# GpSimd makes the low parts of a block of weights in two operations of half the columns

### What does this kernel compute?

```python
def swiglu(h, w_in, w_out):
    gt, up = jnp.split(h @ w_in, 2, axis=-1)
    return (jax.nn.silu(gt) * up) @ w_out

# first block, per layer (D_MODEL = 1024, FF_HIDDEN = 2816)
o, oc = even_mixer(h, hc, ...)        # or odd_mixer: projections, attention, output product
x = x + g_m * o
x = x + g_f * swiglu(hf, ffn_w_in[l], ffn_w_out[l])
...
# second block, per layer
proj = jnp.einsum('bld,dc->blc', xn, w_in)
h = h + jnp.einsum('blc,cd->bld', mix, w_out)
ff = jax.nn.silu(jnp.einsum('bld,df->blf', hn, w_gate)) * jnp.einsum('bld,df->blf', hn, w_up)
return h + jnp.einsum('blf,fd->bld', ff, w_down)
```

### What was edited?

For every block GpSimd issues two subtractions of half the columns each (512 and 512, or 704 and 704) in place of one. Only the second raises `lo_ready`. Nothing else is touched.

```diff
@@ -365,8 +365,10 @@
             with pool.Fori(0, turns) as i:
                 for j in range(SLOTS):
                     pool.wait_ge(s["hi_ready"], 2 * i + (b0 + j + 1))
-                    pool.tensor_tensor(w_lo[:, j, 0:cols], raw[:, j, 0:cols], w_hi[:, j, 0:cols].bitcast(F32), ALU.subtract
-                                       ).then_inc(s["lo_ready"], 1)
+                    for c0 in range(0, cols, cols // 2):
+                        c = slice(c0, c0 + cols // 2)
+                        ins = pool.tensor_tensor(w_lo[:, j, c], raw[:, j, c], w_hi[:, j, c].bitcast(F32), ALU.subtract)
+                    ins.then_inc(s["lo_ready"], 1)
```

### What does the profiler show before the change?

How to read it: one execution, slowest core, us unless ns; L and a number is a source line. 1 busy time by engine, 2 the same in 40 slices (tenths; PEclk the granted TensorE clock), 3 DMA queues, 4 the chain that set the end, 5 groups by cost and what they waited for, 6 DMA issues and landing times.

```text
span 3763.1 us, 59797 instructions
## 1 busy us (share of the span) xinstructions
PE 3514.9 (93%) x24152; PEld 3044.4 (81%) x24152; DVE 1657.5 (44%) x2656; ACT 1269.6 (34%) x1808; POOL 1044.1 (28%) x432
## 2 busy tenths in 40 slices
PE   6998878889999999999999999998999999989998
PEld 4777667777788788788778888978999988778887
DVE  4967654435221223565543245455322454553132
ACT  3544432223111111355544223254432232544222
POOL 1211112212222222121134442222344422224443
PEclk9999889989999999899999999999999999989999
DMA  4310000001432312111123232111222311122322
GB/s 192 129 68 29 30 1 2 2 12 61 179 123 84 140 64 65 34 40 45 41 84 100 90 102 66 63 41 62 78 95 84 100 62 57 46 67 84 100 95 89
DMA packets 65309, 273.56 MB, mean 73 GB/s; under 512 B 9840, under 2 KB 10992, under 8 KB 62064
## 3 DMA queue, kind: packets, MB, share of 16 engines
q1 hardware_dynamic: 61120, 268.04, 20.8%
q10 hardware_dynamic: 4016, 3.03, 0.3%
HBM read 268.95 MB, written 2.10 MB: 72 GB/s over the span
## 4 chain that ended last, share of the span: by engine, by line
issue 60%; PE 20%; POOL 11%; DVE 6%; ACT 1%; DMA 1%; POOLq 0%; SPq 0%; ACTq 0%; DVEq 0%
POOL w_lo L368 10%; PE ps L380 9%; PE ps L1050 3%; DVE arena L1341 2%; DVE arena L1327 1%; DMA raw<-in_even_in 1%; PE ps L1135 1%; PE ps L1546 1%; PE ps L1552 0%; PE ps L1113 0%; DVE arena L1348 0%; PE ps L1455 0%; PE ps L1123 0%; PE ps L1126 0%; POOLq L365 0%
## 5 line engine op out<-in xcount | busy, mean ns | idle before, releaser
L368 POOL TENSOR_TENSOR w_lo<-raw,w_hi 128x1024 fp32r<-128x1024 f32 (+1 forms) x380 | 971.6, 2557 | 2437.6 <-ACT w_hi L315 2437.6
L315 ACT CAST w_hi<-raw 128x1024 fp32r<-128x1024 f32 (+1 forms) x380 | 419.8, 1105 | 1492.4 <-PE ps L380 1170.3
L380 PE MATMUL ps<-act_hi,w_hi 128*128 128x512 f32 (+2 forms) x2304 | 654.4, 338 | 16.6 <-POOL w_lo L368 11.1
L380 PE MATMUL ps<-act_lo,w_hi 128*128 128x512 f32 (+2 forms) x2304 | 651.9, 337 | 0.0
L380 PE MATMUL ps<-act_hi,w_lo 128*128 128x512 f32 (+2 forms) x2304 | 651.5, 337 | 0.0
L380 PEld LDWEIGHTS ps<-act_hi,w_hi 128*128 128x128 f32 x2304 | 406.5, 189 | 77.5 <-issue 24.3
L380 PEld LDWEIGHTS ps<-act_hi,w_lo 128*128 128x128 f32 x2304 | 408.6, 188 | 47.7
L380 PEld LDWEIGHTS ps<-act_lo,w_hi 128*128 128x128 f32 x2304 | 408.5, 189 | 46.0
L512 DVE TENSOR_TENSOR nscr<-nscr,ps 128x512 f32<-128x512 f32 (+2 forms) x132 | 69.7, 556 | 779.7 <-PE ps L380 756.8
L380 PE MATMUL ps<-ff_hi,w_hi 128*128 128x512 f32 (+2 forms) x1056 | 297.1, 336 | 0.0
L380 PE MATMUL ps<-ff_hi,w_lo 128*128 128x512 f32 (+2 forms) x1056 | 297.0, 336 | 0.0
(11 more groups left out here) (420 smaller groups left out, 5716.1 us busy)
## 6 DMA issues: line engine op xcount, KB each, us to landing
raw<-in_gu SPq DMA_DIRECT2D x176, 512.0 KB, 3.3
arena<-in_ada SPq DMA_DIRECT2D x24, 2048.0 KB, 8.2
raw<-in_dn SPq DMA_DIRECT2D x64, 704.0 KB, 4.1
raw<-in_in SPq DMA_DIRECT2D x56, 512.0 KB, 3.3
raw<-in_even_in SPq DMA_DIRECT2D x28, 512.0 KB, 3.5
raw<-in_odd_in SPq DMA_DIRECT2D x24, 512.0 KB, 3.3
raw<-in_out SPq DMA_DIRECT2D x16, 512.0 KB, 3.3
raw<-in_even_out SPq DMA_DIRECT2D x8, 512.0 KB, 3.4
```

The costliest lines, as they stand in the source:

```text
L315: act.copy(w_hi[:, j, 0:cols], raw[:, j, 0:cols]).then_inc(s["hi_ready"], 1)
L368: pool.tensor_tensor(w_lo[:, j, 0:cols], raw[:, j, 0:cols], w_hi[:, j, 0:cols].bitcast(F32), ALU.subtract).then_inc(s["lo_ready"], 1)
L380: mm = pe.matmul(ps[:, 2 * j + b, 0:cn], wt[:, j, w], acts[:, k, c0:c0 + cn], start=(k == 0 and wt is w_hi and acts is hi), stop=(k == kt ...
```

### What were the times without the change?

| what | value |
|---|---|
| time, median of 3 runs | 3759.21 us (3750.0 to 3761.66) |
| profiled execution, its own time | 3764.94 us |
| profiled execution, span | 3763.1 us |
| PE busy | 3514.9 us (93%) |
| DVE busy | 1657.5 us (44%) |
| ACT busy | 1269.6 us (34%) |
| POOL busy | 1044.1 us (28%) |
| granted TensorE clock, mean | 0.967 of full speed |

### What did the forecast say?

The prediction took TensorE, busy for 93% of the span, as the bound. Stalls of 4.2 us and longer existing waits of 1.6 us made 6 us (0.15%) slower: 3765 us, between 3754 and 3779.

### Did it help?

The kernel needs nearly the same time, 0.4% less.

The kernel after took 3744.6 us (median of 6 runs, 3740.85 to 3749.85), that of before 3760.43 us (6 runs, 3750.0 to 3764.09). The ratio is 0.996, with a 95% interval of 0.9941 to 0.9978: faster by 0.4%, where 3765 us (3754 to 3779), 0.15% slower, was forecast. The profiled execution has a span of 3748.1 us.

A forecast was written before the change was run, and what follows sets the result against it.

The forecast's parts named there:

- The prediction's premise: Whole kernel: TensorE bounds it, busy for 93% of the span; what counts is how early GpSimd's low parts are ready.
- tight turn: Gate and up turns with a ScalarE table load: 0.06 us to spare, TensorE stalls 0.21 us each, 4.2 us over 20.
- 0.27 us per block: GpSimd's low part in each of 380 blocks: a second call adds 0.27 us beyond its columns.
- The other term: The 6 times matrix work already waited for a low part: each 0.27 us longer, 1.6 us.
- the 103 forecast: GpSimd over 380 blocks: 103 us more busy time from the second calls, on an engine only 28% busy.
- The forecast cost of 5.8 us: TensorE's stalls in 20 gate and up turns, 4.2 us, and its existing low-part waits, 1.6 us; rounded to 6 us.
- off the path of the end, and worth 1 or 2 us at most: VectorE operations stretched by a low part: halves may let them through earlier, a gain of 1 or 2 us at most.

### Why was the prediction wrong?

**The outcome and its main cause.** The change made the kernel 0.4% faster (3744.6 us against 3760.43). Two parts of about equal size make this up. The first is shown: an operation of VectorE that meets a low part is held until GpSimd's operation ends, and with halves that comes sooner (one operation beside a retention head took 2.10 us before and 1.04 after). Beside the mixers, where attention, retention and the input projections are interleaved, TensorE waits for such operations. With halves there and one operation elsewhere, the span times its mean granted clock, which leaves out what the low clock costs, fell by 11.0 us (1.2 either way). With the cut moved to 7/8 of the columns, the same number of operations in the same places, it fell by 0.5 us (1.8 either way). With halves everywhere, the change itself, it fell by 6.0 us (1.7 either way), as halves away from the mixers cost 3.3 us. The second part is time at the low granted clock: the change lost about 6.6 us less to it (4.9 either way). This part is measured and its cause isn't settled (below).

**The bound.** The prediction's premise that TensorE is the engine to look at, and that a split costs time in the turns in which TensorE has nearly nothing to spare behind the low part, held. With halves only in the gate and up, down and output products the product of span and clock rose by 3.3 us (1.4 either way), and the trace shows its parts: TensorE's first group of waits for a low part grew by 2.5 us, from 11.1 to 13.6, and a tight turn (one of a gate and up product in which ScalarE loads a table ahead of its cast) takes 10.95 us in place of 10.88, 1.4 us over 20 turns.

**The cost of a second operation.** Forecast were 0.27 us per block, from the slope between two lengths. Undisturbed, halves take 2.54 us where the whole took 2.39, so it is 0.15 us. The tight turns therefore lost 0.07 us each and not 0.21. The other term, the six waits for a low part that were there before, was forecast to grow by 1.6 us and grew by 2.5. Over all 380 blocks GpSimd is busy for 127 us more, not the 103 forecast, as halves also take longer where VectorE comes between them (3.08 us in place of 2.49 in one such turn). The forecast cost of 5.8 us was about one and a half times what the trace shows for its two terms (3.9 us). This alone would have left the time at about 3764 us; it isn't what made the prediction wrong.

**The step that failed.** The prediction saw VectorE being stretched, took as its example an operation of 2.77 us in the gated product, and concluded for all of them that this is "off the path of the end, and worth 1 or 2 us at most". For the example this is true: halves in those products alone save 137 us of VectorE's time and gain nothing. Beside the mixers it is false, and there the term failed: it was sized without looking at TensorE's waits for VectorE. The stretched operations there are few, and halves save only 14 us of VectorE's busy time, but TensorE waits for them, and the span times the granted clock falls by 11.0 us. In the kernel before, the same trace that was read for the prediction has the rows:

```profile
PE ps L2367 <- DVE arena L2669: 5.8, 2, 2.9
PE ps L2235 <- DVE arena L2535: 5.2, 2, 2.6
```

These waits are 3.6 and 3.2 us with halves beside the mixers, and 5.2 and 4.8 us with the 7/8 cut there. All waits of TensorE together sum to 236.2 us before, 226.0 with the halves and 236.0 with the 7/8 cut. The prediction looked only for waits that name GpSimd, and a hold of VectorE by GpSimd doesn't appear under GpSimd's name: the wait names VectorE, and the operation on VectorE only looks long.

**The hold.** It follows the length of the GpSimd operation. One operation on VectorE beside a retention head (128x256) took 0.50 us alone, 2.10 us beside a whole low part, 1.87 us with the cut at 7/8, 1.04 us with halves. The Trainium skill's page "Advanced Engine Details and Errata", section "VectorE Performance Modes", says that the second SBUF port of VectorE is shared with GpSimd, and that 2-port VectorE instructions and GpSimd's block each other; its page "GPSIMD Engine Reference", section "Specifications", adds VectorE instructions with two SBUF inputs. This case's traces agree: a copy from PSUM that ran beside the second half took 0.42 us, as it does alone, while one from SBUF to SBUF (768 columns, the high part of the gated product) took 2.58 us on average before and 1.53 us after.

**The clock.** The means of what the low clock cost, against the 115.7 us of the kernel before: 106.6 us with the 7/8 cut everywhere, 107.1 with quarters, 107.4 with the 7/8 cut beside the mixers, 109.2 with halves, 111.3 with halves beside the mixers, 115.6 with halves only in the other products. So it falls, by 4 to 9 us, in every kernel that splits beside the mixers, and also with the 7/8 cut, which hardly shortens the waits. The 115.7 us are a mean over two chips with 113.9 and 119.8 us. Against the kernel before on their own chip, the falls are 2.6 us with halves only beside the mixers (3.9 either way, so it may be nothing) and 7.4, 6.9, 12.4 and 9.6 us with the 7/8 cut everywhere, quarters, the 7/8 cut beside the mixers, and halves everywhere (7 executions). In time alone, the 7/8 cut only beside the mixers (ratio 0.9963 to the kernel before) was as good as the change (0.9961 on the same chip). So the low clock's part of the gain seems not to need the shorter holds. Shorter or moved pauses of TensorE may keep the clock up; this is argued, not shown, and the intervals are wide, 3.5 to 4.9 us either way against the mean over both chips. The Trainium skill's page "TensorE: Matmul & The Clock Gate", Part 1, says that the monitor behind the clock is free-running and does not start anew with the kernel, so that the same kernel has more or fewer cold matmuls from run to run. The runs fit that: the kernel before has a standard deviation of 7.9 us in its span and of 2.4 us in the product of span and clock.

### What carries over to other kernels?

When an engine off the path changes the length of its operations, look for the third engine that shares a resource with it: compare the duration of that engine's operations with the same ones undisturbed, and follow those that are stretched into the waits of the bounding engine, stage by stage. A saving summed over the whole kernel says nothing: here 137 us of saved VectorE time gained nothing and 14 us of it gained 11 us, low clock left out. Split long GpSimd operations only where a stretched VectorE operation is waited for; elsewhere the split only costs. And where the granted clock differs from run to run, compare the span times the granted clock as well as the span.

### What was not expected of the hardware?

The hold works in both directions. In the turns of the gate and up product, the low part of the second slot meets VectorE's low part of the gated product. The single operation of GpSimd took 2.49 us, hardly more than the 2.39 us alone, for it had started first. The two halves take 3.08 us there against 2.54 us alone, because VectorE's operation comes between them. The timeline of GpSimd and VectorE in such a turn, first before, then after:

```profile
1952.08 2.49 POOL L368 TENSOR_TENSOR w_lo<-raw,w_hi 128x1024 fp32r<-128x1024 f32 x1 [1.69 <-ACT w_hi L315]
1952.44 2.68 DVE L517 TENSOR_TENSOR ff_lo<-nscr,ff_hi 128x512 f32 x1
```

```profile
1946.03 3.08 POOL L370 TENSOR_TENSOR w_lo<-raw,w_hi 128x512 fp32r<-128x512 f32 x2 [1.54 <-ACT w_hi L315]
1946.39 1.57 DVE L519 TENSOR_TENSOR ff_lo<-nscr,ff_hi 128x512 f32 x1
```

So a split costs GpSimd 0.15 us where it is alone and 0.6 us where VectorE gets in between.
